# Loading the forward key factor of a gated linear attention by a transposing DMA instead of transposing it on TensorE

**Profile.** How to read it: one execution, slowest core, us unless ns; L and a number is a source line. 1 busy time by engine, 2 the same in 40 slices (tenths; PEclk the granted TensorE clock), 3 DMA queues, 4 the chain that set the end, 5 groups by cost and what they waited for, 6 DMA issues and landing times.

```text
span 1565.7 us, 29924 instructions; the slowest of 8 cores (1559.0 to 1565.7 us)
## 1 busy us (share of the span) xinstructions
PE 1457.9 (93%) x11468; PEld 1072.0 (68%) x11468; DVE 946.8 (60%) x1392; ACT 820.3 (52%) x1205; POOL 35.2 (2%) x63
## 2 busy tenths in 40 slices
PE   5749999999999999999899999999999999999996
PEld 0327766777767676676577778877778777787774
DVE  1136888888888788888734554445544446544454
ACT  1134766667666666666435444455444554444541
POOL 1100000000000000000000000000000000000000
PEclk9779999999999999999999999999999999999998
DMA  9994556555655432224972332223323133322211
GB/s 256 195 160 106 144 147 159 144 164 162 169 156 144 120 122 104 88 106 155 329 223 95 135 135 82 89 102 128 135 96 125 72 127 135 122 96 82 101 55 54
DMA packets 63853, 208.16 MB, mean 133 GB/s; under 512 B 10134, under 2 KB 12182, under 8 KB 57822
## 3 DMA queue, kind: packets, MB, share of 16 engines
q1 hardware_dynamic: 48304, 184.77, 33.9%
q0 software_dynamic: 15408, 21.47, 10.6%
HBM read 158.99 MB, written 79.18 MB: 152 GB/s over the span
## 4 chain that ended last, share of the span: by engine, by line
PE 69%; DVE 12%; issue 6%; ACT 6%; DMA 5%; another core or an unknown queue 1%; DVEq 0%; ACTq 0%; SPq 0%; POOL 0%; POOLq 0%
PE ps L663 28%; PE ps L656 14%; PE ps L530 12%; PE ps L523 8%; DVE qk L1104 3%; DMA W<-w_in 3%; DVE G L1180 3%; DMA W<-w_ada 2%; DVE tmm L1314 1%; DVE T L1087 1%; DVE gu L1172 1%; DVE T L1283 1%; ACT Cb L872 1%; ACT G L926 1%
## 5 line engine op out<-in xcount | busy, mean ns | idle before, releaser
L530 PE MATMUL ps<-hT,W 128*128 128x256 bf16 x3072 | 352.3, 274 | 34.6 <-ACT G L926 19.4
L530 PEld LDWEIGHTS ps<-hT,W 128*128 128x128 bf16 x3072 | 300.7, 98 | 82.3 <-issue 39.3
L523 PE MATMUL ps<-W,hT 128*128 128x512 bf16 x1024 | 234.5, 382 | 14.7 <-DMA W<-w_in 13.0
L663 PE MATMUL ps<-hT,W 128*128 128x256 bf16 x2048 | 229.0, 273 | 2.0 <-DVE wsT L1306 1.7
L663 PEld LDWEIGHTS ps<-hT,W 128*128 128x128 bf16 x2048 | 199.4, 98 | 28.7 <-issue 3.2
L1350 DVE SCALAR_TENSOR_TENSOR qk<-qk,ps 128x1024 f32<-128x1024 f32 x32 | 39.1, 1221 | 245.4 <-PE ps L663 245.4
L523 PEld LDWEIGHTS ps<-W,hT 128*128 128x128 bf16 x1024 | 99.7, 98 | 126.1 <-issue 21.1
L656 PE MATMUL ps<-W,hT 128*128 128x512 bf16 x512 | 118.6, 386 | 4.8 <-DVE tmm L1314 3.2
L656 PE MATMUL ps<-W,vb 128*128 128x512 bf16 x512 | 117.2, 383 | 6.0 <-DVE T L1283 3.1
L663 PE MATMUL ps<-Cf,W 128*128 128x256 bf16 x1024 | 114.4, 273 | 0.0
L663 PEld LDWEIGHTS ps<-Cf,W 128*128 128x128 bf16 x1024 | 100.2, 98 | 11.6
(11 more groups left out here) (168 smaller groups left out, 2210.8 us busy)
## 6 DMA issues: line engine op xcount, KB each, us to landing
xt<-x SPq DMA_DIRECT2D x32, 512.0 KB, 5.1
s_qk<-qk SPq DMA_DIRECT2D x16, 1024.0 KB, 7.0
xt<-s_qk SPq DMA_DIRECT2D x16, 1024.0 KB, 5.4
W<-s_wst SPq DMA_DIRECT2D x6, 2048.0 KB, 11.8
W<-w_ada SPq DMA_DIRECT2D x8, 1024.0 KB, 16.3
W<-w_in POOLq DMA_DIRECT2D x4, 2048.0 KB, 50.6
s_hts<-hT SPq DMA_DIRECT2D x16, 512.0 KB, 2.7
s_v<-vb SPq DMA_DIRECT2D x16, 512.0 KB, 2.6
```

The costliest lines, as they stand in the source:

```text
L523: ins = e.matmul(P[pr][:, H[n]], lhsT=h[:, kc, k * 128:(k + 1) * 128], rhs=W[:, kc, H[n]], start=(kc == 0), stop=(kc == 7))
L530: ins = e.matmul(P[pr][:, m * ST:(m + 1) * ST], lhsT=W[:, kc, c0 + m * 128:c0 + (m + 1) * 128], rhs=h[:, kc, :], start=(kc == 0), stop=(kc ...
L663: ins = e.matmul(P[pr][:, m * ST:(m + 1) * ST], lhsT=W[:, kc, c0 + m * 128:c0 + (m + 1) * 128], rhs=h[:, kc, :], start=(kc == 0), stop=(kc ...
```

**Starting point.**

| | before |
|---|---|
| median of 3 runs | 1569.44 us (1569.21 to 1610.23) |
| span of the profiled execution, slowest core | 1565.7 us (cores 1559.0 to 1565.7) |
| TensorE busy (matmuls) | 1457.9 us, 93% |
| VectorE busy | 946.8 us, 60% |
| ScalarE busy | 820.3 us, 52% |
| DMA packets of SyncE's and ScalarE's hardware queue, share of 16 engines | 33.9% |
| mean granted TensorE clock | 0.980 |

**Computes.**

```python
p = h @ w_in            # h: normalised, conditioned x; p is split into q, k, v, z_gla, ra_f, ra_b, u, vs, z_gmlp, m_gla, m_gmlp
k_end = k * jnp.exp(b_last - b)
attn = jnp.where(mask, jnp.einsum('bhntd,bhnsd->bhnts', q_t, k_t), 0.0)
o_intra = jnp.einsum('bhnts,bhnsv->bhntv', attn, v)
chunk_kv = jnp.einsum('bhnsd,bhnsv->bhndv', k_end, v)      # the state product
def step(state, inp):
    d, kv = inp
    return d[..., None] * state + kv, state
o_inter = jnp.einsum('bhntd,bhndv->bhntv', q_t, states)
y_gla = (o * silu(z_gla)) @ w_br_gla                        # o: both directions, normalised per head
y_gmlp = (u * sg * silu(z_gmlp)) @ w_br_gmlp
merged = sigmoid(m_gla) * y_gla + sigmoid(m_gmlp) * y_gmlp
out = rmsnorm(x + gate * (merged @ w_out))
```

**Modification.** In stages 1 to 15 of the second phase the eight transposes and ScalarE's copy are gone. SyncE issues a DMA that transposes the forward key factor of the next stage (128 x 1024, bf16, 256 KB) from DRAM into the same tile `ktok`, behind the load of v. The transposed blocks lie in the order (head, half) instead of (half, head), hence the index `m`. The first state product takes the place of the transposes, ahead of the gate projection. Stage 0 keeps the transposes and the copy.

```diff
+        ktokT = flat(ktok).rearrange("p (m t) -> p m t", t=128)
...
+        def load_kt(e, s):
+            e.wait_ge(st_qk, 16 * (q_of(s) + 1))
+            e.wait_ge(b_kt, 1)
+            e.wait_ge(r_kv, n_kv(s - 1))
+            e.dma_start_transpose(out=ktokT, in_=qks[s][:, KF * D:(KF + 1) * D]).then_inc(ld_kt, 16)
...
                         load_v(e, s + 1)
+                        load_kt(e, s + 1)
                         load_sb(e, s + 1)
...
             def kv(s, k):
                 for h4 in range(4):
-                    ins = e.matmul(P[d][:, h4 * 256:(h4 + 1) * 256], lhsT=ktok[:, k, h4 * 128:(h4 + 1) * 128],
+                    m = 4 * k + h4 if s == 0 else 2 * h4 + k
+                    ins = e.matmul(P[d][:, h4 * 256:(h4 + 1) * 256], lhsT=ktokT[:, m, :],
                                    rhs=vb2[:, k, h4 * 256:(h4 + 1) * 256], start=True, stop=True)
...
                     attn(c, 1)
+                    e.wait_ge(ld_v, 16 * (s + 1))
+                    e.wait_ge(ld_kt, 16 * s)
                     e.wait_ge(v_bm, 2 * j + 1)
-                    trans_kf()
+                    kv(s, 0)
                     e.wait_ge(ld_h[s % 2], 16 * (s // 2 + 1))
                     e.wait_ge(v_bm, 2 * j + 2)
                     tm(b, Wst, h, 0).then_inc(r_zg, 1)
                 if 1 <= s < NST:
-                    e.wait_ge(ld_v, 16 * (s + 1))
-                    e.wait_ge(b_kt, s + 1)
-                    kv(s, 0)
                     e.wait_ge(v_cp, 2 * s + 1)
...
             def kf_copy(s):
                 e.wait_ge(r_kt, s + 1)
-                if s >= 1:
-                    e.wait_ge(r_kv, n_kv(s - 1))
-                else:
-                    e.wait_ge(p_kv, n_kv(NST - 1))
+                e.wait_ge(p_kv, n_kv(NST - 1))
                 e.activation(out=flat(ktok), in_=PB[d][:, 0:1024], func=AF.Copy).then_inc(b_kt, 1)
...
                     a_copy(s, 0)
                     a_copy(s, 1)
-                    kf_copy(s)
                     silu_zg(s, 0)
```

More of the change, by code:

```diff
@@ L231, in build_program @@
         (v_cp, v_T, v_Ts, v_wo, v_xr, v_og, v_bg, v_bm, v_mrg, v_fin) = sems("v_", "cp T Ts wo xr og bg bm mrg fin")
-        ld_fg, ld_qk, ld_v, ld_sb = sems("", "ld_fg ld_qk ld_v ld_sb")
+        ld_fg, ld_qk, ld_v, ld_sb, ld_kt = sems("", "ld_fg ld_qk ld_v ld_sb ld_kt")
         ld_h, ld_pr, ld_x, st_o = [[sem("%s%d" % (n, i)) for i in range(k)] for n, k in
```

**Predicted.** The prediction took TensorE as the engine without slack in a steady stage of the second phase. 15 stages times 0.44 us gave a gain of 6.6 us, hence 1563 us, range 1556 to 1582.

**Outcome.** About level: a run takes 0.44% less time than it did.

The changed kernel takes 1561.58 us (median of 4 runs, 1560.98 to 1566.16) against 1569.67 us for the kernel before (median of 4 runs, 1569.21 to 1610.23). The ratio of the two is 0.9956 with a 95% interval of 0.9941 to 0.9971; 0.44% of 1569.67 us is 6.9 us, and the interval reaches from 4.6 to 9.3 us.

What follows compares the result with a forecast made beforehand.

Steps and rivals of the forecast that it cites:

- No gain from removing the transposes and the copy: Head of a steady second-phase stage: product replaces transposes, about 0.44 us each; projection starts unchanged, ScalarE isn't the limit, so no gain.
- The gain as the hole behind the projection: Behind the gate projection: the moved product leaves a hole, so the first output group starts 0.44 us sooner each stage.
- The later wait on the second state update: Ahead of the output projection: TensorE's 0.23 us wait for VectorE moves up 0.44 us with the second product, staying as large.
- The sum: Over the second phase: 15 stages, the first keeping its path, times 0.44 us, a gain of 6.6 us.
- The transfer: Added 256 KB load behind the load of v: some 36 us free before its use, so it would be hidden.
- The strongest way to the other side: Transfer lands after 40 us or blocks its queue: about 4 us wait per stage, 15 times, about 1630 us; slower chance 0.16.
- The allowance of six times a plain load's 5.4 us: Added transfer: even six times the 5.4 us landing of a plain load of four times the bytes would be hidden.

**Why the prediction was right, and the term that was a little too large.**

**The main cause.** The kernel became faster (1569.67 to 1561.58 us, ratio 0.9956) because the first state product, 0.44 us of TensorE, moved ahead of the gate projection, into time in which TensorE had to wait for VectorE's merge anyway. A stage of the second phase fell from 48.25 to 47.82 us. With the transposing DMA kept but the product put back behind the gate projection, the idle time ahead of the projection was 0.66 us, the stage 48.26 us, and the phase 726.7 us against 726.9 us before: nothing was gained. With the product moved and the eight transposes run as well, the stage was 47.88 us. So of the 0.43 us a stage, the removal of the transposes, once the product is moved, brings 0.06 us, and the move the rest.

The transposing DMA counts because it makes the move possible. In the kernel before, ScalarE's copy into the tile that the product reads was done only at 1306.15 us (1305.12 + 1.03), behind the start of the projection at 1305.10 us:

```profile
1305.12 1.03 ACT L951 ACTIVATE ktok<-ps 128x1024 bf16<-128x1024 bf16 x1
```

With that copy the product could not have stood ahead of the projection without holding it up. This is read from the trace; no run moves the product and keeps the copy.

**No gain from removing the transposes and the copy.** The prediction said that swapping transposes for the product would leave the start of the gate projection where it was, because the projection waits for the merge. That is what the trace shows: 0.82 us from the start of the slot to the projection in both kernels, and a wait of 0.21 us before, 0.22 us after. ScalarE lost 13.8 us of busy time, and the run with the product put back shows that this brought nothing.

**The gain as the hole behind the projection.** It was forecast at 0.44 us a stage and measured 0.43 us.

**The later wait on the second state update.** The prediction had this wait, 0.23 us ahead of the output projection, moving along unchanged in all stages. In a steady stage it does: 0.24 us after. The step that missed is this "in all stages". ScalarE's chain did not move: its SiLU of the gate projection, the sums of squares and the copy of the state start from the end of the projection, which stayed, while TensorE reaches the second output group 0.44 us sooner. The copy of the state and the first matmul of the second output group in a steady stage, before and then after:

```profile
1312.49 1.08 ACT L971 ACTIVATE Sb<-T 128x1024 bf16<-128x1024 f32 x1
...
1314.19 0.27 PE L691 MATMUL ps<-vb,al4b 128*128 128x256 bf16 x1
```

```profile
1314.96 1.08 ACT L976 ACTIVATE Sb<-T 128x1024 bf16<-128x1024 f32 x1
...
1316.22 0.27 PE L700 MATMUL ps<-vb,al4b 128*128 128x256 bf16 x1
```

The copy ends 8.47 us behind the projection's start in both kernels; it used to be 0.62 us ahead of the output group and is now 0.18 us ahead. In three stages, on every core, this became a new wait. The waits of TensorE in the second phase, core 6, before and then after (columns: total us, times, longest):

```profile
PE ps L656 <- DVE tmm L1314: 3.2, 15, 0.2
PE ps L656 <- DVE T L1283: 3.1, 13, 0.2
```

```profile
PE ps L664 <- DVE tmm L1318: 3.3, 15, 0.2
...
PE ps L664 <- DVE T L1287: 2.9, 12, 0.2
...
PE ps L700 <- ACT Sb L976: 0.7, 3, 0.2
```

One of the three, the first stage of the second sequence, in the timelines of ScalarE and then TensorE of the changed kernel:

```profile
1164.24 1.08 ACT L976 ACTIVATE Sb<-T 128x1024 bf16<-128x1024 f32 x1
```

```profile
1165.47 0.27 PE L700 MATMUL ps<-vb,al4b 128*128 128x256 bf16 x1 [0.24 <-ACT Sb L976]
```

The copy of the state ends at 1165.32 (1164.24 + 1.08), and the second output group has waited 0.24 us for it. That stage has four matmuls fewer in its first output group, since a sequence starts without a forward state. The other two waits, at 1118.49 and 1499.81 us, lie in the last stage of each sequence, which has no second state product. In all three the second output group comes up sooner still than in a steady stage. In the first stage of the second sequence the new wait takes the place of the one on the state update, so it is the two last stages that lose 0.24 us each.

**The sum.** The prediction took 15 stages times 0.44 us, 6.6 us. By the trace it is 15 times 0.43 us less twice 0.24 us, 6.0 us. Over the 14 changed stages between the first and the last score group, one of them with the new wait, that makes 14 times 0.43 less 0.24, 5.8 us, and 5.8 us were measured there (726.9 to 721.1 us). The whole kernel's ratio, 0.9956, is 6.9 us with an interval of 4.6 to 9.3 us and holds both. That the forecast of 1563 us lies 1.4 us from the measured 1561.58 us is in part luck: the medians of the two kernels differ by 8.1 us, 2 us more than the trace accounts for, and the runs of the changed kernel alone differ by 5 us.

**The transfer.** The strongest way to the other side was a transposing DMA that lands 40 us after its issue or blocks the queue. It landed in 6.9 us in the median, and in 19.6 us at most on any core, with 35.7 us to spend, and the kernel before with this transfer added and unused had a stage of 48.26 us against 48.25. The allowance of six times a plain load's 5.4 us was far from being needed.

**What to carry to other kernels.**

Before taking work off the busiest engine, look at what the next instruction on it waits for. Here that was another engine: the 0.45 us of transposes taken away became 0.45 us more idle time, and the gain came from what could be moved into the wait. A wait of 0.21 us in the trace of the kernel before stood for 0.66 us of room, as the work ahead of it hid the rest. Then look for the next chain that did not move along: here 0.18 us was left in a steady stage before ScalarE's copy of the state would hold TensorE up. The added transfer, issued most of a stage before its use, showed no cost; put the landing time (here 6.9 us) against that window (here 35.7 us) before fearing such a transfer.

**What was not expected.**

**Issuing the transposing DMA took longer than a plain one, and the first took longest.** The line that issues it, in the changed kernel (min/median/max ns), the first of the 15 in the timeline, and a plain load of four times the bytes:

```profile
L281 SPq DMA_TRANSPOSE ktok<-s_qk x15: 1344/1452/8514, 804.1 to 1462.3; - x15
```

```profile
804.12 8.51 SPq L281 DMA_TRANSPOSE ktok<-s_qk  x1
...
1317.78 0.33 SPq L264 DMA_DIRECT2D xt<-s_qk  x1
```

That is 1.45 us against 0.33 us, and 8.5 us for the first; over the eight cores of this execution the medians are 1.4 to 2.4 us and the longest 8.3 to 11.1 us. In a steady stage only the load of the backward state stood behind it in SyncE's queue, wanted most of a stage later, and the next issue after that, a store of outputs, came 28 us on; so it cost nothing here. Whether the longer issue would delay what follows in a queue of closely packed loads is not shown by any run.

**It moves in small packets.** The hardware queue's line on the page, after:

```profile
q1 hardware_dynamic: 64144, 188.70, 35.1%
```

Before it was 48304 packets and 184.77 MB. The 15 transfers added 15840 packets for 3.93 MB, 1056 each, about 250 bytes a packet. All of them are under 512 bytes: over all queues the packets of that class went from 10134 of 63853 to 25974 of 79692.
